# Decoder layer on eight cores: first loads of two stages issued inside the stage before them, and two value loads of the samples issued earlier

### What is the reference?

```python
def hybrid_mixer(h, pos, kv_bufs, shift_prev, wkv_prev, lw):
    proj = jnp.einsum('btd,dc->btc', h, lw['w_in'])
    a_cols, s_cols, gate_a, gate_b = split_cols(proj, [A_COLS, SHIFT_COLS, D_MODEL, D_MODEL])
    ...
        if kv_bufs is None:
            o, lse = dilated_window_prompt(q, k, v, window, dilation)
        else:
            o, lse = dilated_window_sample(q, k_all, v_all, window, dilation, buf.shape[1])
    ...
    o_a = jnp.sum(alpha * jnp.stack(outs, axis=0), axis=0).reshape(Bn, T, A_WIDTH)
    o_b, shift_last, wkv_last = rwkv7_time_mix(s_cols, shift_prev, wkv_prev, lw)
    y_a = o_a @ lw['w_proj_a']
    y_b = o_b @ lw['w_proj_b']
    merged = jax.nn.sigmoid(gate_a.astype(jnp.float32)) * y_a + jax.nn.sigmoid(gate_b.astype(jnp.float32)) * y_b
    out = (merged @ lw['w_out']).astype(h.dtype)
```

### What does the change do?

At four places DMAs move. (1) The first load of `hc` and the constants of stage D are issued by SyncE near the end of stage B, ahead of its last store to `oaT_scr`, and four casting loads by GpSimd at the end of its stage B. (2) Stage B no longer waits for its stores to `oaT_scr` at its end; VectorE waits for them in unit 0 of stage D, and SyncE before a load of `oaT_scr`. (3) The first `hc1` and `qc1` of the merge are issued in step 37 of the 41 of stage D; stage D no longer waits for its stores to `obT_scr` at its end, and the loads of `oc1` wait for those they need. The tiles of the merge are moved by 192 columns. (4) The samples' cached values `Vc[1]` and `Vc[2]` are loaded at blocks 23 and 27 and not at block 40.

```diff
+                if t in (NB + 7, NB + 11, 2 * NB + 8):
+                    j = {NB + 7: 1, NB + 11: 2, 2 * NB + 8: 0}[t]
+                    if j == 0:
+                        s.wait_ge(*BV.to("sprod", 11))
+                    s.dma_start(out=Vc[j][:],
+                                in_=ck_d[j][:, 0:GROUPS[j][0]:GROUPS[j][1], 512:1024].rearrange("b m c -> m b c")).then_inc(d_vc, 16)
                 if t == 2 * NB + 8:
-                    for j in range(3):
-                        if j == 0:
-                            s.wait_ge(*BV.to("sprod", 11))
-                        s.dma_start(out=Vc[j][:],
-                                    in_=ck_d[j][:, 0:GROUPS[j][0]:GROUPS[j][1], 512:1024].rearrange("b m c -> m b c")).then_inc(d_vc, 16)
                     s.wait_ge(d_sq, 48)
...
+                if t == NQ + 3:
+                    s.wait_ge(*BP.to("proj", NQ - 1, 2))
+                    s.wait_ge(*BP.to("S", NQ - 1, 0))
+                    s.wait_ge(*BP.to("S", NQ - 1, 1))
+                    s.wait_ge(d_spill, 16)
+                    D_first_loads(s)
...
             for i in range(2):
                 s.wait_ge(d_kv[i], 16 * stores_before(NQ, i))
-                s.wait_ge(d_oa[i], 16 * NB // 2)
...
             p.wait_ge(d_bmask, 16)
+            p.wait_ge(*BP.to("proj", NQ - 1, 2))
+            D_first_casts(p)
...
-        def D_pool(p):
+        def D_first_casts(p):
             for dst, src in ((bonesb[:], bones_d), (eye2, i64x2_d), (maskG[:], maskG_d), (maskL[:], maskL_d)):
                 p.dma_start(out=dst, in_=src).then_inc(d_dcp, 16)
+
+        def D_first_loads(s):
+            s.dma_start(out=hc[0][:], in_=hT_d[:, :, 0:512]).then_inc(d_hc[0], 16)
+            for dst, src in ((mu_c[:], mu_c_d), (cols8[:], cols8_d), (w2a2[:], w2a2_d), (bo2[:], bo2_d)):
+                s.dma_start(out=dst, in_=src).then_inc(d_dc, 16)
+            for dst, src in ((cen[:], cen_d), (gnc[:], gnc_d), (g2a[:], g2_d[0:128, :]), (g2b[:], g2_d[128:160, :])):
+                s.dma_start(out=dst, in_=src).then_inc(d_dc2, 16)
+
+        def D_pool(p):
...
         def D_sync(s):
-            s.dma_start(out=hc[0][:], in_=hT_d[:, :, 0:512]).then_inc(d_hc[0], 16)
-            for dst, src in ((mu_c[:], mu_c_d), (cols8[:], cols8_d), (w2a2[:], w2a2_d), (bo2[:], bo2_d)):
...
             for t in range(NU + LAG_O):
                 hh, n, a_, cg = unit(t)
+                if t == NU + LAG_C:
+                    s.wait_ge(*DV.to("A", NU - 1))
+                    s.wait_ge(*DG.to("KT", NU - 1))
+                    s.wait_ge(*DP.to("gate", 27))
+                    s.wait_ge(*DV.to("Mst", NU - 1))
+                    for i in range(2):
+                        s.wait_ge(d_oa[i], 16 * NB // 2)
+                    s.dma_start(out=hc1[0][:], in_=hT_d[:, :, 0:512]).then_inc(d_in[0][0], 16)
+                    s.dma_start(out=qc1[0][:], in_=qT_d[:, :, 0:512]).then_inc(d_in[0][1], 16)
...
-            s.wait_ge(d_ob[0], 16 * 16)
-            s.wait_ge(d_ob[1], 16 * 16)
             s.wait_ge(d_wkvp, 32)
...
                     v.reciprocal(out=dinv[:], in_=dinv[:]).then_inc(*DV.by("D2", e))
+                    if e == 0:
+                        for i in range(2):
+                            v.wait_ge(d_oa[i], 16 * NB // 2)
...
-            pad1 = sb(ph, "pad1", [128, 512], BF16)
+            pad1 = sb(ph, "pad1", [128, 336], BF16)
             Wg = sb(ph, "Wg", [128, 8, 2048], BF16)
             hc1 = [sb(ph, f"hc1{i}", [128, 8, 512], BF16) for i in range(2)]
+            pad2 = sb(ph, "pad2", [128, 192], BF16)
...
                 for j, (dst, src) in enumerate(((hc1, hT_d), (qc1, qT_d), (oc1, obT_d))):
+                    if ch == 0 and j < 2:
+                        continue
                     if ch >= 2:
                         s.wait_ge(*EP.to("m", (ch - 2) * 8 + 7, 3))
+                    if j == 2 and ch < 2:
+                        for i in range(2):
+                            s.wait_ge(d_ob[i], 16 * (10 + 6 * ch))
                     s.dma_start(out=dst[ch % 2][:], in_=src[:, :, c0:c0 + n_]).then_inc(d_in[ch % 2][j], 16)
```

More of the change, by code:

```diff
@@ L1062, in D_sync @@
         def D_sync(s):
-            s.dma_start(out=hc[0][:], in_=hT_d[:, :, 0:512]).then_inc(d_hc[0], 16)
-            for dst, src in ((mu_c[:], mu_c_d), (cols8[:], cols8_d), (w2a2[:], w2a2_d), (bo2[:], bo2_d)):
-                s.dma_start(out=dst, in_=src).then_inc(d_dc, 16)
-            for dst, src in ((cen[:], cen_d), (gnc[:], gnc_d), (g2a[:], g2_d[0:128, :]), (g2b[:], g2_d[128:160, :])):
-                s.dma_start(out=dst, in_=src).then_inc(d_dc2, 16)
             for t in range(NU + LAG_O):
                 hh, n, a_, cg = unit(t)
+                if t == NU + LAG_C:
[7 more added lines that the diff above has]
+                    s.dma_start(out=qc1[0][:], in_=qT_d[:, :, 0:512]).then_inc(d_in[0][1], 16)
                 if t % 4 == 0 and cg < 7:
```

### What did one profiled run look like?

One profiled execution on the slowest core, in us unless ns is written; L12 is line 12 of the kernel. 1 busy time (PEld: TensorE's weight loads), 2 busy tenths in 40 slices (PEclk: granted clock), 3 DMA queues, 4 the chain that ended last, 5 costly groups with the idle time before them and its releaser, 6 DMA issues.

```text
span 2595.1 us, 60319 instructions; the slowest of 8 cores (2552.4 to 2595.1 us)
## 1 busy us (share of the span) xinstructions
PE 2129.3 (82%) x22666; PEld 1185.3 (46%) x22857; DVE 1336.7 (52%) x2300; ACT 1036.3 (40%) x2349; POOL 450.0 (17%) x599
## 2 busy tenths in 40 slices
PE   2899998676367887878888888766999789999998
PEld 1455554233135555545555555532454334444443
DVE  3575656676255766666676667442345431211233
ACT  5465665454134555536455554310212331111111
POOL 0343223233121111221111111110011001111000
PEclk9999999788677889878888888656999999999999
DMA  9825207752200001260101000425143745454232
GB/s 214 196 92 134 65 35 139 46 97 51 64 22 6 28 4 32 31 55 12 31 11 32 6 18 15 64 44 121 42 103 70 214 115 58 53 62 50 61 113 83
DMA packets 152586, 174.45 MB, mean 67 GB/s; under 512 B 74812, under 2 KB 120268, under 8 KB 151272
## 3 DMA queue, kind: packets, MB, share of 16 engines
q1 hardware_dynamic: 65600, 119.68, 17.7%
q0 software_dynamic: 86704, 50.91, 15.7%
HBM read 162.93 MB, written 50.91 MB: 82 GB/s over the span
## 4 chain that ended last, share of the span: by engine, by line
PE 60%; DVE 13%; issue 10%; ACT 8%; DMA 6%; POOL 1%; DVEq 0%; SPq 0%; another core or an unknown queue 0%; ACTq 0%; POOLq 0%
PE ps L1107 23%; PE ps L2089 12%; PE ps L1956 8%; PE ps L2128 6%; PE ps L478 4%; DMA oaT_scr<-t_oaT 3%; DVE t_nr L751 2%; ACT t_Pq L640 1%; DVE t_G L1507 1%; POOL t_kb L708 1%; DMA t_Axst<-x 1%; PE ps L2028 1%; DVE t_NW L1670 1%; ACT t_Lt L1503 1%; PE ps L1286 1%
## 5 line engine op out<-in xcount | busy, mean ns | idle before, releaser
L1107 PE MATMUL ps<-t_hc,t_Wr 128*128 128x512 bf16 (+1 forms) x806 | 204.3, 399 | 56.4 <-DMA t_bo<-bo 28.2
L478 PE MATMUL ps<-t_W,t_hT 128*128 128x512 bf16 x736 | 182.8, 397 | 16.1 <-ACT t_Vr L676 7.3
L2105 DVE TENSOR_TENSOR t_actT<-t_sgl,ps 128x512 bf16<-128x512 f32 (+1 forms) x110 | 62.1, 581 | 254.5 <-PE ps L2089 254.2
L2089 PE MATMUL ps<-t_hF,t_WU 128*128 128x512 bf16 (+1 forms) x880 | 174.2, 337 | 0.0
L2089 PE MATMUL ps<-t_hF,t_WG 128*128 128x512 bf16 (+1 forms) x847 | 171.8, 337 | 2.9 <-ACTq L165 0.9
L1107 PE MATMUL ps<-t_NW,t_Lt 64*64 64x128 bf16 (+1 forms) x2560 | 113.0, 241 | 69.0 <-DVE t_NW L1670 36.1
L640 ACT ACTIVATE t_Pq<-ps,t_nm 128x256 bf16<-128x256 f32 (+1 forms) x384 | 158.5, 441 | 24.6 <-DVE t_mx L759 13.4
L2128 PE MATMUL ps<-t_Wd,t_actT 128*128 128x512 bf16 (+1 forms) x733 | 160.7, 379 | 1.8 <-DVEq L165 1.1
L2098 ACT ACTIVATE t_sgl<-ps 128x512 f32<-128x512 f32 (+1 forms) x110 | 56.3, 512 | 253.8 <-PE ps L2089 253.8
L649 ACT COPY t_Pk<-ps 128x1024 bf16<-128x1024 bf16 (+1 forms) x96 | 82.3, 858 | 183.9 <-PE ps L527 171.9
L1407 ACT ACTIVATE t_tmix<-ps,t_mu_c 128x512 f32<-128x512 f32 (+1 forms) x108 | 74.2, 687 | 191.5 <-PE ps L1107 130.7
(11 more groups left out here) (357 smaller groups left out, 4522.2 us busy)
## 6 DMA issues: line engine op xcount, KB each, us to landing
t_hc<-hT_scr SPq DMA_DIRECT2D x12, 1024.0 KB, 9.1
kv_p<-t_kv SPq DMA_DIRECT2D x21, 512.0 KB, 2.7
num_scr<-t_nr SPq DMA_DIRECT2D x32, 264.0 KB, 2.9
t_nr<-num_scr SPq DMA_DIRECT2D x16, 528.0 KB
t_Axst<-x SPq DMA_DIRECT2D x16, 512.0 KB, 11.8
t_Rxst<-x SPq DMA_DIRECT2D x16, 512.0 KB, 4.7
x_scr<-t_Rxst SPq DMA_DIRECT2D x16, 512.0 KB, 2.9
t_Yxst<-x_scr SPq DMA_DIRECT2D x16, 512.0 KB, 4.2
```

Source lines behind the costliest of these rows:

```text
L478: ins = pe.matmul(pb[M1_ if j == 1 else M0_], lhsT=hT[:, kc, tok0:tok0 + d * 127 + 1:d], rhs=W3[k % 2][j][:, kc, :], start=(kc == 0), stop ...
L1107: return pe.matmul(out, lhsT=lhsT, rhs=rhs, start=start, stop=stop, skip_group_check=True)
L2089: ins = pe.matmul(pb[2 * (i % 2) + j][:, 0:n_], lhsT=W[f % 2][:, kc, :], rhs=hF[:, kc, hc0:hc0 + n_], start=(kc == 0), stop=(kc == 7), ski ...
L2105: v.tensor_tensor(out=actT[:, i // 5, oc0:oc0 + n_], in0=sgl[i % 2][:, 0:n_], in1=pb[2 * (i % 2) + 1][:, 0:n_], op=ALU.mult).then_inc(*FV. ...
```

### How fast was the old version?

| | before |
|---|---|
| time, median of 3 runs | 2624.52 us (2621.24 to 2762.47) |
| the profiled execution's own time | 2596.64 us |
| its span, slowest core | 2595.1 us |
| spans of all cores | 2552.4 to 2595.1 us |
| TensorE (PE) busy | 2129.3 us, 82% |
| VectorE (DVE) busy | 1336.7 us, 52% |
| ScalarE (ACT) busy | 1036.3 us, 40% |
| chain that ended last, by engine | PE 60%, DVE 13%, issue 10%, ACT 8%, DMA 6% |

### What happened to the run time?

Change in run time: -1.2%.

The kernel after took 2580.78 us (median of 4 runs, 2576.45 to 2600.96) against 2622.88 us before (4 runs): a ratio of 0.9878, 95% interval 0.9838 to 0.9917, so 32 us faster (22 to 42). A second measurement on one chip gave 0.9895 (0.9856 to 0.9934). In some executions the cores of one die run at a lower granted clock and take longer; the ratios leave those out (the two medians do not, and lie 42 us apart), and where a profile fell in one, only the cores of its other die are read.

A forecast was written before the change was run, and what follows sets the result against it. The prediction took DMA alone to bound the kernel at the two stage boundaries. Savings of 14, 12 and 0 to 2 us made about 27 us of 2624.5, so 2598 us, range 2578 to 2620.

The forecast's parts named there:

- First term: Boundary from attention to RWKV: store leaves the path, loads issued about 6 us before it; 14 us saved, between 22 and 10.
- second branch: Boundary from attention to RWKV: loads stand behind part of a queue of earlier stores; start near 690 us, 10 us saved.
- Second term: Boundary from RWKV to merge: store and activation load leave the path, about 16 us, less 2 to 5 us; taken as 12.
- Third term: The samples' two value loads: they ended no wait of TensorE in the rows, so worth 0 to 2 us.
- The way to slower: SyncE's new waits and the early 1.5 MB delay RWKV's last stores and the merge's weights; gaps only move, time 2635 us.

### Why was the prediction right?

The prediction said 27 us from two shortened standstills (14 and 12) and next to nothing from the samples' loads, so 2598 us. Measured were 32 us (22 to 42), and 27 us (17 to 38) when it was measured again. The mechanism was right, two standstills of TensorE at stage boundaries where it waits for DMAs, but that the sum came so close is in part luck: both large terms were put too high, and the traces of all cores show 16 and 20 us in two profiles. What the time shows beyond that lies within its interval and was found in no stage.

**The main cause is the shorter standstill between attention and RWKV.** TensorE stood still there for 28.1 us on the mean of the eight cores before and for 18.3 and 17.0 us in two profiles after. With the loads and waits of this boundary changed and nothing else, the kernel was 17 us faster (11 to 23; ratio 0.9934, 0.9910 to 0.9958), more than half of the whole.

**First term, 14 us: right in kind, 3 to 4 us too high.** The prediction weighed 22 us, if the loads ran beside the attention stores, against 10 us, if they stood behind part of a queue of them, and took a value between. The traces show the size of the second branch: 9.8 and 11.1 us. The first small constant took 13.9 us from its issue to its landing and not 7.2, and SyncE needed 17.0 us to issue the nine first loads of RWKV and not 8.5. When the loads were issued two steps of the attention loop earlier and only after the store ahead of them had landed, it was 7.2 us and 7.9 us again; two steps earlier without that wait it was 12.8 and 13.4 us. So a store not yet landed, and not the volume of the loads, made them slow. It is not that the loads' packets wait in line for the store's: those had run 1.1 us after the first load's issue, and after that the load's own packets took 165 ns each on the mean and not 80. The Trainium skill states of the order ("DMA: Bandwidth & Descriptors", "Queues, rings and completion order") that on each DMA engine descriptors are consumed in ring order. The trace does not contradict it, but standing behind the store's packets is only that 1.1 us here.

**The standstill itself goes by how early the loads are issued.** In both runs with the loads moved further ahead it fell to 1.9 us, with the loads slow (23.1 us for all nine) or quick (16.5 us): issued 20 to 33 us ahead of the last attention output, and GpSimd's casting loads ahead of them, they had landed before the boundary either way. In the change as made they were issued 5 to 9 us ahead of it.

**What that term left out.** The prediction took the store off the path and gave the meeting of the engines no price. It had one: GpSimd's drain at the end of the attention stage lasted until its four casting loads (constants of RWKV) had landed, 0.6 to 0.7 us after the last of them on every core, and the last attention store, now behind the loads in SyncE's program, was issued late, on the slowest core 14.8 us after its data was ready. There the engines met at 685.1 us, 17.4 us after the last attention output, and the constant that RWKV's first projection waited for landed at 686.4 us. The path changed from "store, then loads" to "loads, with the meeting behind GpSimd's share of them".

**Second term, 12 us: right in kind, 2 to 6 us too high.** The prediction said 16 us for the earlier activations less 2 to 5 us for a new wait. The standstill ahead of the merge fell from 14.9 us to 3.5 and 0.9 us, and the stretch up to the first matmul on RWKV's outputs grew by 5.4 and 5.3 us, since their load was issued only at the boundary and landed 11.96 us later on the slowest core. That is a little over the 2 to 5 us: the prediction gave the twenty matmuls ahead of this wait 8 us, but at the pace it read (4.81 us for 14) they take 6.9 us, and 6.7 us were measured in the kernel before. Net 6.0 and 8.7 us, and 10.0 us in a run with the merge's early loads alone. That run was in turn 3 us faster (-4 to 10): the time is that of the slowest core, and RWKV's length differs by 39 us between the cores of one profile, so an 8 us gain is at the edge of what these runs resolve. The 16 us were read from the slowest core before, whose standstill of 17.4 us was the longest of the eight (13.0 to 17.4).

**Third term, 0 to 2 us: not contradicted.** With the samples' loads alone the ratio was 0.9989 (0.9963 to 1.0015), 3 us faster (-4 to 10), and the mean span of the cores 2563.9 us against 2563.8.

**The way to slower** (SyncE's new waits and the early 1.5 MB hold up RWKV's last stores and the merge's weights) showed in part: on three of eight cores of one profile the last weight load landed 4.6 to 8.1 us after RWKV's end and held the merge by 5.6 to 9.1 us. In four other profiles with the merge's early loads it came to no more than 0.1 us. It was worth 2.6 us on the mean of the cores (3.5 less 0.9). That these loads made the weights late is not shown: with them alone, none was.

### What carries over to other kernels?

A load moved ahead of a stage boundary gains what its lead allows, counted against the time it takes to land there and not against the time it took in the quiet after the boundary: look at which stores have not landed when it is issued (nine loads took 25 us beside one, 15 to 17 us without). Count a drain of GpSimd at the boundary as a wait for the DMAs that GpSimd issued. Here loads issued 5 to 9 us ahead of the boundary removed 10 or 11 of 28 us, and the same loads 20 to 33 us ahead removed 26, beside a store or not. With eight cores that scatter by 40 us in one stage, read a change of 10 us from the stages of all cores, and let the timed ratio only bound it.

### What did the runs show of the hardware?

- GpSimd's drain ends 0.6 to 0.7 us after the last DMA that GpSimd issued has landed: on all eight cores at the boundary ahead of RWKV, in both profiles of the kernel after. Before, with no such load under way, the same drain ended 2.1 to 3.3 us ahead of the last attention output.
- A DMA issue of SyncE is no fixed 0.4 to 0.7 us. With a store not yet landed single issues took up to 8.5 us (core 0 after), and all that stood behind them in SyncE's program waited; with none under way, up to 3.7 us in the kernel before, and 4.5 us where the loads were issued earlier but after the store had landed.
- An attention store of 128 KB took 16.45 us to land on the slowest core before, of which its packets took the first 1.9 us; then no DMA packet of the core ran for 16 us, until the next load. The 128 KB store of RWKV's outputs took 4.04 us. The pieces are 256 B and 1024 B; that this makes the difference is not shown.
- Loads that run while such a store has not landed have slower packets: 1024 B took 165 ns on the mean of the eight cores after, and 80 ns in the kernel before.
